# A ring of gathered rows cut from six pairs to four, its memory used as a third slot for weights

### What does this kernel compute?

```python
def first_block(x, ...):
    for l in range(2):
        hn = modulate(rms_norm(h), ...)            # shifts and scales come from c @ ada_w
        mix = hgrn2_mixer(hn, w_in, ...) if l == 0 else stick_breaking_mixer(hn, k_sh, v_sh, w_q, w_out)
        h = h + g1 * mix
        h = h + g2 * peer_ffn(modulate(rms_norm(h), ...), w_q, subkeys, u, v)
        if l == 0:
            k_sh, v_sh = shared_kv(h, ...)         # (h @ kv_w)
    return rms_norm(h)

def peer_ffn(...):      # experts, gates: 4 heads x the best 16 of 128 x 128 keys
    hid = einsum('cd,ced->ce', xc, take(u, ec))    # 64 rows of 1024 for each token
    w = gates * gelu(hid)
    return einsum('ce,ced->cd', w, take(v, ec))    # 64 rows of 1024 for each token

def second_block(x, ...):
    proj = rms_norm(x) @ w_in                      # 3840 columns
    h = x + (sigmoid(gate_conv) * (conformer_conv(u) @ w_conv_out)
             + sigmoid(gate_attn) * (sliding_window_attention(q, k, v) @ w_attn_out)) @ w_out
    h = h + hierarchical_moe(rms_norm(h), ...)     # 32 experts, w_gate, w_up, w_down, 2 per token
    return rms_norm(h)
```

### What does the change do?

The region `r3` leaves the ring and becomes a third slot for weights, used from the first layer's second input pass (`hgrn_in1`) on, in the order r3, w1, w0. The ring has four pairs, in `r2` and `r4`. The semaphores that count arrivals and uses follow the new slots. The expert matrices are given other regions, and two of them instead of three are loaded before the weight stream ends.

```diff
--- before.py
+++ after.py
@@ -76,10 +76,17 @@
 
         ident = mem("ident", 0, P)
         ones = mem("ones", 0, P)
-        W = [mem("w0", 0, KD, 512), mem("w1", 0, KD, 512)]
+        W = [mem(n, 0, KD, 512) for n in ("w0", "w1", "r3")]
+
+        def slot_no(i):
+            after = i - marks["hgrn_in1"]
+            return i % 2 if after < 0 else (2, 1, 0)[after % 3]
 
         def wslot(i):
-            return W[i % 2]
+            return W[slot_no(i)]
+
+        def last_in_slot(i):
+            return max((j for j in range(i) if slot_no(j) == slot_no(i)), default=None)
 
 
         COL_EPS, COL_LB, COL_OMLB, COL_ON, COL_L0, COL_L1 = 0, 8, 16, 24, 40, 48
@@ -122,12 +129,12 @@
             add(f"conv_out{hf}", [A["w_conv_out_2"][0].rearrange("(k p) n -> p k n", p=P)])
             add(f"out2{hf}", [w_cols(A["w_out_2"][0], 512 * c) for c in range(2)])
 
-        EXPERT_AT = {marks["attn_out1"]: 0, marks["out21"]: 1, marks["out21"] + 1: 2}
+        EXPERT_AT = {marks["attn_out1"]: 0, marks["out21"]: 1}
 
         def load_weights(sp):
             for i, src in enumerate(stream):
                 if i >= 2:
-                    slot_free(sp, i - 2)
+                    slot_free(sp, last_in_slot(i))
                 if i == marks["peer_q00"]:
                     sp.wait_ge(sem("a_pe"), a_pe(0, "dl11"))
                     sp.dma_start(QUERY_W, w_cols(A["peer_w_q"][0], 0)).then_inc(sem("query_w"), 16)
@@ -136,7 +143,7 @@
                 if i in (marks["attn_out0"], marks["attn_out1"]):
                     dst = wslot(i).rearrange("p k n -> p (k n)").rearrange("p (j n) -> p j n", n=D)
                     for a in range(2):
-                        sp.dma_start(dst[64 * a:64 * a + 64], src[a]).then_inc(sem(f"w_ready{i % 2}"), 16)
+                        sp.dma_start(dst[64 * a:64 * a + 64], src[a]).then_inc(sem(f"w_ready{slot_no(i)}"), 16)
                     continue
                 dst = wslot(i)
                 if i in (marks["conv_out0"], marks["conv_out1"]):
@@ -145,11 +152,13 @@
                     dst = keys_raw(i)
                 elif src.shape[2] != 512:
                     dst = dst[:, :, 0:src.shape[2]]
-                sp.dma_start(dst, src).then_inc(sem(f"w_ready{i % 2}"), 16)
+                sp.dma_start(dst, src).then_inc(sem(f"w_ready{slot_no(i)}"), 16)
 
         def slot_free(sp, i):
 
-            if i >= marks["in20"]:
+            if i is None:
+                sp.wait_ge(sem("a_act"), a_act(0, "sc3"))
+            elif i >= marks["in20"]:
                 hf = i >= marks["in21"]
                 sp.wait_ge(sem("c_pe"), c_pe(hf, C_LAST_USE[i - marks[f"in2{int(hf)}"]]))
             elif i >= marks["kv0"]:
@@ -164,11 +173,11 @@
 
         def w_arrived(pe, i):
 
-            n = i // 2 + 1
+            n = sum(slot_no(j) == slot_no(i) for j in range(i + 1))
             for c in (marks["attn_out0"], marks["attn_out1"]):
-                if i >= c and i % 2 == c % 2:
+                if i >= c and slot_no(i) == slot_no(c):
                     n += 1
-            pe.wait_ge(sem(f"w_ready{i % 2}"), 16 * n)
+            pe.wait_ge(sem(f"w_ready{slot_no(i)}"), 16 * n)
 
 
         ENG = ("pe", "act", "dve", "pool")
@@ -327,9 +336,9 @@
         Q2 = 2 * PH
         NS = NSEL // GR
         PAIR = 2
-        NR = 6
+        NR = 4
         TILES = 2 * TT
-        RING = lambda n, k: mem(("r2", "r4", "r3")[n % NR // 2], (n % 2 * PAIR + k) * D, D)
+        RING = lambda n, k: mem(("r2", "r4")[n % NR // 2], (n % 2 * PAIR + k) * D, D)
         order = lambda alone: ([(0, 0, s) for s in range(NS)] + [(0, 1, s) for s in range(alone)]
                                + [step for s in range(NS - alone) for step in ((1, 0, s), (0, 1, alone + s))]
                                + [(1, 0, s) for s in range(NS - alone, NS)] + [(1, 1, s) for s in range(NS)])
@@ -2289,7 +2298,7 @@
             link(dve.tensor_reduce(m2(M_DEST, TT * TOPE), m2(M_BIG, TT * TOPE, NE), AXIS_X, ALU.add))
             dve.tensor_copy(m2(M_DSTI, TT * TOPE, dt=U32), m2(M_DEST, TT * TOPE))
 
-        EREGS = ("r2", "r3", "r4", "r6", "r1", "r5", "w1")
+        EREGS = ("r2", "r4", "r6", "r1", "r5", "r3", "w1")
         e_slot = lambda e, m: (3 * e + m) % len(EREGS)
 
         def EW(e, m):
@@ -2323,10 +2332,10 @@
                 if q == 0:
                     sp.wait_ge(sem("u_used"), U_ALL(TILES - 1))
                     sp.wait_ge(sem("v_used"), V_ALL(TILES - 1))
-                if q == 3:
+                if q == 2:
                     sp.wait_ge(sem("c_act"), c_act(1, "silu"))
                     sp.wait_ge(sem("c_pe"), c_pe(1, "ga3"))
-                if q == 5:
+                if q == 4:
                     sp.wait_ge(sem("c_dve"), c_dve(1, "lg1"))
                     sp.wait_ge(sem("c_act"), c_act(1, "x7_7"))
                 if q >= len(EREGS):
@@ -2497,7 +2506,7 @@
         def _(sp):
             setup_sp(sp)
             load_weights(sp)
-            expert_weights_sp(sp, range(3, 3 * NE))
+            expert_weights_sp(sp, range(2, 3 * NE))
             for t in range(TT):
                 sp.wait_ge(sem("norm_xn"), t + 1)
                 sp.dma_start(out[0, t * P:(t + 1) * P, :], H(t)).then_inc(sem("stored"), 16)
```

### What does the profiler show before the change?

One profiled execution on the slowest core, in us unless ns is written; L12 is line 12 of the kernel. 1 busy time (PEld: TensorE's weight loads), 2 busy tenths in 40 slices (PEclk: granted clock), 3 DMA queues, 4 the chain that ended last, 5 costly groups with the idle time before them and its releaser, 6 DMA issues.

```text
span 2898.0 us, 29695 instructions
## 1 busy us (share of the span) xinstructions
PE 2211.1 (76%) x11113; PEld 1263.9 (44%) x11113; DVE 1555.0 (54%) x3350; ACT 470.0 (16%) x784; POOL 1091.6 (38%) x1229
## 2 busy tenths in 40 slices
PE   5999495786583686674886577479897799999994
PEld 3675363433352342453542364233685433333331
DVE  2777699735868326867126873951245233233333
ACT  1203111120101410112410110210122111111111
POOL 1111345655656646645555754465100000000001
PEclk8999697897796898896897688689798799999997
DMA  8996599999999999999799999899643468989995
GB/s 309 344 360 237 197 357 402 406 387 368 373 403 406 388 345 377 367 403 379 278 352 366 396 402 372 310 345 403 228 161 104 176 276 352 412 333 410 410 410 190
DMA packets 266572, 977.45 MB, mean 337 GB/s; under 512 B 26173, under 2 KB 32421, under 8 KB 254151
## 3 DMA queue, kind: packets, MB, share of 16 engines
q0 software_dynamic: 169664, 615.13, 55.3%
q1 hardware_dynamic: 90480, 353.93, 31.6%
q10 hardware_dynamic: 6296, 6.57, 0.7%
HBM read 951.92 MB, written 23.63 MB: 337 GB/s over the span
## 4 chain that ended last, share of the span: by engine, by line
PE 48%; DMA 20%; DVE 19%; POOL 6%; issue 4%; ACT 2%; SPq 1%; POOLq 0%; DVEq 0%; ACTq 0%
PE psum L196 17%; DMA arena<-in_peer_u_dram,arena 9%; PE psum L2365 8%; DMA arena<-in_peer_v_dram,arena 7%; DVE arena L469 7%; POOL arena L457 6%; PE psum L562 5%; PE psum L2347 5%; PE psum L2384 4%; DMA arena<-in_ada_w_dram 2%; PE psum L1451 1%; DVE arena L1895 1%; PE psum L2341 1%; DVE arena L663 1%; DMA arena<-in_hgrn_w_in_dram 1%
## 5 line engine op out<-in xcount | busy, mean ns | idle before, releaser
L196 PE MATMUL psum<-arena 128*128 128x256 f32 (+3 forms) x3784 | 986.4, 422 | 85.8 <-DMA arena<-in_w_in_dram 17.9
L196 PEld LDWEIGHTS psum<-arena 128*128 128x128 f32 x3784 | 713.6, 199 | 374.7 <-issue 237.5
L469 DVE CUSTOM_DVE_ANT_0 arena<-arena,psum 128x1024 f32<-128x1024 f32 x512 | 597.2, 1216 | 149.4 <-DMA arena<-in_peer_u_dram,arena 148.3
L457 POOL DMA_INDIRECT arena<-in_peer_v_dram,arena x512 | 495.1, 967 | 367.6 <-PE psum L562 195.8
L457 POOL DMA_INDIRECT arena<-in_peer_u_dram,arena x512 | 487.6, 952 | 344.9 <-DVE arena L469 177.7
L562 PE MATMUL psum<-arena 128*32 128x512 f32 x2048 | 313.5, 743 | 185.8 <-DMA arena<-in_peer_v_dram,arena 185.8
L2365 PE MATMUL psum<-arena 128*64 128x512 f32 x1088 | 240.8, 595 | 0.0
L2459 POOL DMA_DIRECT2D y_slots<-arena x68 | 36.2, 533 | 521.2 <-DVE arena L2445 519.1
L562 PEld LDWEIGHTS psum<-arena 128*32 128x32 f32 x2048 | 67.6, 124 | 372.7 <-issue 364.5
L2431 DVE TENSOR_TENSOR arena<-arena,psum 64x512 f32<-64x512 f32 x34 | 23.5, 692 | 236.8 <-ACT arena L2398 236.8
L2347 PE MATMUL psum<-arena 128*64 128x512 f32 x576 | 143.7, 622 | 6.6 <-DVE arena L2407 6.6
(11 more groups left out here) (370 smaller groups left out, 2117.0 us busy)
## 6 DMA issues: line engine op xcount, KB each, us to landing
arena<-in_w_gate_dram SPq DMA_DIRECT2D x32, 2048.0 KB, 19.5
arena<-in_w_up_dram SPq DMA_DIRECT2D x32, 2048.0 KB, 10.5
arena<-in_w_down_dram SPq DMA_DIRECT2D x32, 2048.0 KB, 15.1
arena<-in_ada_w_dram POOLq DMA_DIRECT2D x20, 2048.0 KB, 11.7
arena<-in_hgrn_w_in_dram SPq DMA_DIRECT2D x16, 2048.0 KB, 17.1
arena<-in_w_in_dram SPq DMA_DIRECT2D x14, 2048.0 KB, 17.7
arena<-in_peer_w_q_dram SPq DMA_DIRECT2D x8, 2048.0 KB, 14.3
arena<-in_kv_w_dram SPq DMA_DIRECT2D x8, 2048.0 KB, 20.6
```

The lines of the kernel that those rows point to most:

```text
L196: last = pe.matmul(o, lhsT=lhs(k), rhs=rhs(k), start=start and k == 0, stop=stop and k == n - 1)
L457: pool.indirect_dma_start(RING(n, k), None, (U_TAB, V_TAB)[v], bass.IndirectOffsetOnAxis(ap=at, axis=0))\
L469: last = dve.tensor_tensor_reduce(out=row, in0=row, in1=bank(XB0, 0, D), scale=1.0, scalar=0.0, op0=ALU.mult, op1=ALU.add, accum_out=par_s ...
```

### How fast was the old version?

| | |
|---|---|
| median of 3 runs | 2895.97 us |
| the profiled execution: its time, its span | 2899.59 us, 2898.0 us |
| busy: PE, DVE, POOL, ACT | 76%, 54%, 38%, 16% |
| DMA moved | 977.45 MB, mean 337 GB/s |
| indirect gathers (software queue) | 615.13 MB, 55.3% of 16 engines' span |
| loads of weights and the rest (hardware queue q1) | 353.93 MB, 31.6% |
| chain that ended last | PE 48%, DMA 20%, DVE 19%, POOL 6%, issue 4% |

### Faster or slower?

New time over old: 1.0606, so slower.

The kernel after takes 3071.13 us (median of 8 runs, 3064.0 to 3077.82) against 2895.58 us (8 runs): 1.0606 times as long, 95% interval 1.0588 to 1.0624, so 175.6 us slower. The profiled execution spans 3067.5 us against 2898.0 us. It executed the same 29,695 instructions and moved the same 977.45 MB; the mean rate fell from 337 to 319 GB/s.

The account below looks back on a forecast made before the run. Transfers were taken to set the pace of the gathers, from about 300 to 2040 us. From 2896 us, 12 us of stalls were added, 7 us for the third slot and 13 us as gathers end subtracted: 2888 us, range 2850 to 2955.

Parts of the forecast that it names:

- The step that failed: Gathers, 300 to 2040 us: four pairs hold about 10 us of transfer against a 7 us round trip, so saturated stretches stay saturated.
- The 2 MB that move from the ring to the weights are the same prefetch: Ring and weight slots: 2 MB leave the ring for the weights, so the bytes that can be fetched ahead stay the same.
- The certain gain: As the gathers end: the second input matrix, for which PE waits 14.62 us, loads one matrix earlier, gaining 13 us.
- Losses only where PE or DVE is held up: Saturated gather stretches: 1 to 1.5 us lost for each of some 10 stalls of PE or DVE, about 12 us.
- The rival that the prediction named: Gathers: four pairs can't ride out consumers' stalls, DMA idles 3% of 1,740 us, 52 us, about 2928 us; slower: 0.38.
- One expert matrix less preloaded costs nothing: Before the experts start: preloading one matrix less should cost nothing, since few bytes move there.

### Why was the prediction wrong?

The main cause: the ring of four pairs cannot hold the round trip of a gather of `v`. Cut alone, with the weights left in two slots, it made the kernel 186.6 us slower (3081.0 against 2894.41 us), more than the 175.6 us of the whole change. Some 139 us of that were lost where rows of `v` are gathered. There a step is four blocks (2 MB), and TensorE's weighted sum over them frees their places together. Most of the rest, 45.5 us, was lost in the steps of `u`, where VectorE's two dot products free each pair by itself.

- **The step that failed: four pairs hold about 10 us of transfer, issue, dot and latency come to about 7 us, so the saturated stretches stay saturated.** Three things in that sum were off. It was made for `u` and carried over to `v`, where the sum frees two pairs at once, so that four blocks have to be issued in a row: 4 x 1.24 us (0.94 us busy and 0.30 us between), where the prediction had 1.9 us for two, from busy times alone. It allowed 2.5 us for the landing, and no row was read for it; a gather of `v` takes 5.4 us from issue to landing at the least in the kernel before, and mostly 5.5 to 6.4 us on the chains of these runs. And where it had 2.4 us for the dots of a pair, the sum takes 3.3 to 3.64 us when PE has waited for it. Together 3.72 us to the last issue, some 6.2 us of landing and 3.6 us of sum are 13.6 us. Measured turns were mostly 13.4 to 14.2 us. Six pairs hold three steps, 4.5 us of loop for each, less than the 5.12 us that the transfers need, so they set the pace at 408 GB/s; four pairs hold two steps, 6.8 us or more, and the same steps ran at 305 GB/s.
- **What shows that it is this loop.** With a ring of five pairs and nothing else changed the second pair of a step waits for two blocks instead of four: the turn was 10.2 to 11.0 us, and the steps with `v` kept 29% of the loss. With half the sum left out the turn fell from 13.4 to 12.2 us, and four pairs then cost 138.7 us against six instead of 186.6 us. A loss in proportion to the bytes would have been near 95 us with five pairs; 63 us was measured (2957.52 against 2894.41 us). With half the sum some 18 us in the steps with `v` are not accounted for.
- **Of the three, the landing weighs most.** Put right alone it makes the turn 1.9 + 6.2 + 2.4 = 10.5 us, over the 10.2 us that the transfers of four pairs take at 408 GB/s; the issues and the sum put right without it make 3.7 + 2.5 + 3.6 = 9.8 us, still under. That is arithmetic from the rows; no run changed the landing. The Trainium skill, "DMA: Bandwidth & Descriptors", section "Anatomy of one DMA — SWDGE (gpsimd) path", fits about 2.0 us plus the bytes over 436 GB/s for one DMA issued from GpSimd, which for 0.5 MB is 3.2 us (an estimate from that page). The trace doesn't agree for these gathers: 5.4 us at the least in the kernel before, 4.0 us at the least in the kernels of the experiments, and medians of 5.9 us and more. By that fit the loop would be about 10.5 us, and four pairs would have cost little.
- **The sum that PE waits for ran at the lower clock.** In a turn of the changed kernel (from 1046.84 us) the sum that PE waited for, after 5.00 us of idle time, ran at a granted clock of 0.50 (the 1.2 GHz level) and took 3.64 us; the other sum of the same turn, right behind other matmuls, ran at 1.00 (2.4 GHz) and took 1.92 us. The slower one is the one in the loop.
- **The 2 MB that move from the ring to the weights are the same prefetch.** They are not worth the same. The third slot cut PE's waits for weights from 65.0 to 5.7 us, but these waits mostly stood beside gathers that set the pace anyway: against the ring of four pairs alone it brought, together with the changed expert regions, 10 us (3081.0 to 3071.13 us), and the gathers took 1877 us with it and without it.
- **The certain gain: PE waits 14.62 us for the second input matrix as the gathers end.** A misreading. The chain of waits had `2069.90 14.62 DMA`, and a DMA piece on the chain is the time that the transfer took, not time in which PE stood still. The timeline of the kernel before shows PE at work on the matrix before it nearly all the while, and 0.88 us of idle time:

```profile
2053.91 29.77 PE L196 MATMUL psum<-arena 128*128 128x256 f32 x128 [0.93 <-ACT arena L1798]
...
2084.57 1.73 PE L1675 MATMUL psum<-arena 128*64 128x256 f32 x14 [0.88 <-DMA arena<-in_w_in_dram]
```

  With the third slot the same matmuls took 27.89 us and the next followed at once: 2.8 us less instead of 13 us. Only 0.9 us of that is the wait. The rest goes with the clock: the first 2 us of these matmuls ran at a granted clock of 0.50 before and of 1.00 after, and no run here shows why. From the start of this second half to the end of the span the gain was 7.6 us (848.7 against 841.1 us); with the ring cut alone that part took 848.8 us, so the gain comes with the rest of the change and not with the ring.
- **Losses only where PE or DVE is held up, 12 us.** Where `v` is gathered without other matmuls beside it, the loss came turn after turn, and the gathers lost 185 us in all. The rival that the prediction named, four pairs too few and DMA idle for 3% of the time, had the right side and under a third of the size (52 us), because it counted stalls and not the loop. Stalls are what the steps of `u` lost, as told below, and there they cost 47 us.
- **One expert matrix less preloaded costs nothing.** Nothing in the trace speaks against it: from the first matmul behind that input matrix to the end of the span the kernel took 808.7 us against 813.4 us.

The 47 us in the steps of `u` come with the ring as well (45.5 us with the ring alone), but by another way. Where loads of weights run beside them, nothing was lost. In the third window's steps of `u`, from 1210 to 1230 us of the kernel before, the queues were (packets, MB, share of 16 engines; the gathers are the software queue, the loads q1):

```profile
q0 software_dynamic: 1421, 5.17, 65.7%
q1 hardware_dynamic: 1416, 2.87, 37.7%
```

and from 1328 to 1388 us of the kernel after:

```profile
q0 software_dynamic: 4253, 15.47, 65.7%
q1 hardware_dynamic: 4255, 8.58, 37.6%
```

At 402 and 401 GB/s in all, the gathers had 64% of the bytes with six pairs in the ring and with four. The Trainium skill, "DMA: Bandwidth & Descriptors", section "Queues, rings and completion order", says that each DMA engine goes round the queues that have work. The trace agrees: the two queues moved as many packets as each other, whatever the depth of the ring.

The time went where no loads run. Counted from the DMA packets of the two traces in pieces of 2 us, the parts of these steps in which loads moved under 10 GB/s took 403 us in the kernel after against 357 us before; the parts with loads took 360 us against 359 us. Here are the last 50 us of the third window's steps of `u`, before and after (stretch, busy us of PE, its weight loads, DVE, ACT and POOL with instructions, clock, DMA share, GB/s):

```profile
1316.00:1366.00 50.00, 23.21 (x127) 19.89 (x128) 42.49 (x75) 13.32 (x14) 30.36 (x33) 0.68 1.02 408
1438.00:1488.00 50.00, 30.07 (x161) 25.87 (x162) 37.95 (x66) 19.98 (x21) 26.22 (x28) 0.77 0.88 328
```

VectorE also has the layer's own work to do there, and while it does, no pair of `u` comes free. With six pairs the transfers went on at 408 GB/s, with four they did not: POOL's waits for VectorE before gathers of `u` grew from 177.7 to 247.8 us. So for `u` the ring does ride out stalls, as the prediction had it, and only the price was off. No run took VectorE's other work away, so that this is the cause is read from the traces and not shown by an experiment.

### What carries over to other kernels?

Before a ring of buffers is cut, add up one turn of it: from the freeing of a place through the issues of everything that is freed with it, the shortest time from issue to landing that the trace shows, and the use that frees it again. Divide by the number of such groups that the ring holds, and compare with what the transfers need for one. As long as the quotient is the smaller, depth is spare; beyond that point the turn sets the pace. Here the rows of the kernel before would have told it: 3.7 us of issues, 5.4 us of landing and 3.6 us of sum are 12.7 us for two steps, and the transfers need 10.2 us. A DMA piece on the chain of waits is a transfer's duration; what an engine loses to it is read from the idle time in the timeline.

### What was not expected of the hardware?

- An indirect gather of 128 rows of 4 KB lands 5.4 us after its issue at the least in the kernel before, 4.0 us at the least in the kernels of the experiments, and mostly 5.5 to 6.4 us on a loop that waits for it, though 0.5 MB is 1.3 us of transfer at 408 GB/s.
- The DMA share tells only a part of a loss: it fell from 1.03 to 0.86, by 17%, where the rate fell from 408 to 305 GB/s, by 25%.
- Beside a steady stream of loads the gathers keep their share of the transfers, 64% of the bytes, with four pairs in the ring as with six.
